# Output projection of a hybrid layer: a third head's contraction block as three rounded products

**Profile.** How to read it: one execution, slowest core, us unless ns; L and a number is a source line. 1 busy time by engine, 2 the same in 40 slices (tenths; PEclk the granted TensorE clock), 3 DMA queues, 4 the chain that set the end, 5 groups by cost and what they waited for, 6 DMA issues and landing times.

```text
span 994.3 us, 17577 instructions
## 1 busy us (share of the span) xinstructions
PE 966.9 (97%) x5670; PEld 775.8 (78%) x5671; DVE 712.1 (72%) x1148; ACT 444.1 (45%) x820; POOL 212.2 (21%) x240
## 2 busy tenths in 40 slices
PE   8999999999999999999999999997999999999996
PEld 4899998999999898799976677666676676767674
DVE  4544988157699943458976656688988888788888
ACT  4543211354321134769862323213646555554634
POOL 3020000000000000414451011002453444434414
PEclk7999999999999999999999999989999999999998
DMA  9964344323434313132265234456779999998857
GB/s 360 369 228 148 126 150 179 118 85 107 169 107 151 129 43 97 43 128 69 65 189 199 106 127 168 151 213 231 261 199 305 276 288 298 290 301 233 257 155 310
DMA packets 66399, 184.70 MB, mean 186 GB/s; under 512 B 9602, under 2 KB 22532, under 8 KB 66332
## 3 DMA queue, kind: packets, MB, share of 16 engines
q1 hardware_dynamic: 57060, 151.02, 43.2%
q0 software_dynamic: 7632, 27.79, 11.5%
q10 hardware_dynamic: 1648, 5.10, 1.3%
HBM read 149.73 MB, written 34.16 MB: 185 GB/s over the span
## 4 chain that ended last, share of the span: by engine, by line
PE 88%; DVE 5%; DMA 3%; ACT 1%; issue 1%; SPq 1%; POOLq 0%; ACTq 0%; POOL 0%; DVEq 0%
PE psum L1499 48%; PE psum L1396 27%; PE psum L1482 6%; PE psum L1773 2%; PE psum L1456 2%; DMA RA<-in_w_ada 1%; DMA RB<-in_w_exp 1%; PE psum L1614 1%; PE psum L1664 1%; PE psum L1389 1%; DMA RC<-in_w_out 1%; PE psum L1358 1%; PE psum L1797 1%; ACT RE L997 0%; PE psum L1654 0%
## 5 line engine op out<-in xcount | busy, mean ns | idle before, releaser
L1396 PEld LDWEIGHTS psum<-input_parts,weight_parts 128*128 128x128 f32 x1824 | 267.8, 188 | 15.5 <-issue 12.3
L1396 PE MATMUL psum<-input_parts,weight_parts 128*128 128x320 f32 x1824 | 275.4, 311 | 1.6 <-DVE input_parts L1929 1.6
L1013 ACT ACTIVATE weight_parts<-RW 128x1024 fp32r<-128x1024 f32 x46 | 48.6, 1057 | 207.2 <-PE psum L1396 161.5
L1499 PE MATMUL psum<-expert_parts,row_of_slot 128*128 128x512 f32 x404 | 133.9, 396 | 0.6 <-ACT row_of_slot L1272 0.6
L1936 DVE TENSOR_TENSOR weight_parts<-RW,weight_parts 128x1024 fp32r<-128x1024 f32 x46 | 56.3, 1224 | 92.9 <-ACT weight_parts L1013 92.5
L1499 PE MATMUL psum<-RB,RW 128*128 x216 | 97.9, 596 | 2.8 <-ACT heads_weight L1268 1.4
L1499 PEld LDWEIGHTS psum<-expert_parts,row_of_slot 128*128 128x128 f32 x404 | 75.7, 188 | 23.8 <-issue 8.4
L820 POOL TENSOR_TENSOR RE<-RE,RA 2x2048 f32<-2x2048 f32 x2 | 9.0, 4516 | 328.0 <-DMA RA<-in_b_ada 327.9
L1280 ACT ACTIVATE expert_parts<-RB 128x2048 fp32r x27 | 51.7, 1916 | 55.7 <-DVEq L2457 20.8
L1499 PEld LDWEIGHTS psum<-RB,RW 128*128 128x128 f32 x216 | 39.0, 191 | 43.0 <-issue 43.0
L1499 PE MATMUL psum<-expert_parts,heads_weight 128*128 128x512 f32 x164 | 67.9, 455 | 0.0
(11 more groups left out here) (410 smaller groups left out, 1754.2 us busy)
## 6 DMA issues: line engine op xcount, KB each, us to landing
RB<-in_w_exp SPq DMA_DIRECT2D x96, 512.0 KB, 8.1
RW<-in_w_in SPq DMA_DIRECT2D x46, 512.0 KB, 3.3
RW<-in_w_late SPq DMA_DIRECT2D x32, 512.0 KB, 4.3
RA<-in_w_ada SPq DMA_DIRECT2D x10, 512.0 KB, 13.4
RW<-gm_scratch SPq DMA_DIRECT2D x20, 256.0 KB, 3.5
h_scratch<-RE SPq DMA_DIRECT2D x10, 512.0 KB, 2.7
acc_scratch<-RA SPq DMA_DIRECT2D x10, 512.0 KB, 3.8
RB<-acc_scratch SPq DMA_DIRECT2D x10, 512.0 KB, 9.2
```

Source lines behind the costliest of these rows:

```text
L1013: nc.scalar.activation(spl[:, r, 0], raw[:, r], ACT.Copy).then_inc(whi_ok, 1)
L1396: last = nc.tensor.matmul(psum[:, 2 * r + g, 0:GW], spl[:, r, wv, k], hT[:, xv, k, g * GW:(g + 1) * GW], start=(k == 0 and wv == 0 and xv ...
L1499: return nc.tensor.matmul(out, lhsT, rhs, start=start, stop=stop, **kw_)
```

**Old kernel.**

- median of 3 runs: 995.36 us
- profiled execution, its own time: 996.12 us
- span of its profile: 994.3 us
- TensorE matmuls busy: 966.9 us (97%)
- TensorE weight loads busy: 775.8 us (78%)
- VectorE busy: 712.1 us (72%)
- ScalarE busy: 444.1 us (45%)
- granted TensorE clock, mean: 0.985

**Reference program.**

```python
mix = jnp.concatenate([fourier_mix(xa, w_fnet), conv_mix(xb, ...), out_c], axis=-1)
x = x + ga1 * (mix @ w_out)                       # the output projection
h = rmsnorm(x, g2) * (1.0 + sc2) + sh2
x = x + ga2 * moe(h, w_router, b_router, w_eg, w_eu, w_ed)   # grouped top-2 of 16 experts
return rmsnorm(x, final_g)
```

**Modification.** From tile 4 on block 6 (the third head) is also three rounded products. Its weight's high part goes where the gate row of the prompt was, its low part over the raw weight block 6, its activations' parts into another free stretch. ScalarE gets one copy of 128 x 1024 and one of 128 x 128 for each tile, VectorE one subtraction of each kind. The `half_ps` signal of tile 3 comes behind block 6 instead of block 5.

```diff
+        free_h = 10 * HT + 2 * D + 8 * NE * (NT - 3) + D
+        backp = slot_parts[:, free_h:free_h + 4 * P].rearrange("p (b v t) -> p b v t", b=2, v=2)
+        back_hi = slot_parts[:, (NSLOT + 10) * HT:(NSLOT + 10) * HT + D]
...
+        back_lo = row_of_slot[:, 2 * D:3 * D]
...
             act.wait_ge(mix_ok, NH * t + 2)
             nc.scalar.activation(headp[:, t % 2, 0], PT[:, h, QQ:QQ + 2, cols], ACT.Copy).then_inc(whi_ok, 1)
+            if t == MORE:
+                nc.scalar.activation(back_hi, wout(HK + 2), ACT.Copy).then_inc(whi_ok, 1)
+            act.wait_ge(mix_ok, NH * t + 3)
+            nc.scalar.activation(backp[:, t % 2, 0], PT[:, h, QQ + 2, cols], ACT.Copy).then_inc(whi_ok, 1)
...
+                if k == HK + 2 and t >= MORE and g != 1:
+                    pe.wait_ge(wlo_ok, back_split(t))
...
+                elif k == HK + 2 and t >= MORE:
+                    parts = backp[:, t % 2, 0], backp[:, t % 2, 1], back_hi, back_lo
...
-                if (k == HK - 1 or (k == HK + 1 and t == MORE - 1)) and g is None:
+                if (k == HK - 1 or (k == HK + 2 and t == MORE - 1)) and g is None:
                     last.then_inc(half_ps, 1)
...
             nc.vector.tensor_tensor(headp[:, t % 2, 1], PT[:, h, QQ:QQ + 2, cols], headp[:, t % 2, 0].bitcast(F32), ALU.subtract).then_inc(wlo_ok, 1)
+            dve.wait_ge(whi_ok, back_split(t))
+            if t == MORE:
+                nc.vector.tensor_tensor(back_lo, wout(HK + 2), back_hi.bitcast(F32), ALU.subtract).then_inc(wlo_ok, 1)
+            nc.vector.tensor_tensor(backp[:, t % 2, 1], PT[:, h, QQ + 2, cols], backp[:, t % 2, 0].bitcast(F32), ALU.subtract).then_inc(wlo_ok, 1)
```

More of the change, by code:

```diff
@@ L281, in program @@
     D_U = KD * 2 * FE
-    SPLIT0 = 2 * NCH + HK + NT - 1 + 2 + NT - MORE
+    SPLIT0 = 2 * NCH + HK + 3 * (NT - 1) - 2 * MORE + 5
     yb = RE[:, 0:2 * D].rearrange("p (b c) -> p b c", b=2)
@@ L476, in mix_split, with back_split @@
     def mix_split(t):
-        return 2 * NCH + (1 if t == 1 else HK + t if t <= MORE else HK + 2 * t - MORE + 2)
+        return 2 * NCH + (1 if t == 1 else HK + t if t <= MORE else HK + 3 * t - 2 * MORE + 3)
     def heads_split(t):
-        return 2 * NCH + HK + 2 * t - MORE + 3
+        return mix_split(t) + (3 if t == MORE else 1)
+    def back_split(t):
+        return 2 * NCH + HK + 3 * t - 2 * MORE + 5
     def wout_split(k):
```

**Predicted.** From tile 4 the output projection was taken as bound by TensorE alone, tile 8 by VectorE's routing. Stall 3.1, gains -1.2 and -0.3, routing +0.2 gave +1.8 us: 997.1 us, range 995.8 to 998.3.

**Outcome.** The edit cost 0.51% of the run time.

| | before | after |
|---|---|---|
| median of 6 runs | 995.67 us | 1000.57 us |
| lowest to highest | 994.94 to 997.34 | 998.65 to 1003.89 |
| profiled execution, its own time | 996.12 us | 998.65 us |
| span of its profile | 994.3 us | 996.9 us |
| granted TensorE clock, mean | 0.985 | 0.985 |

The ratio is 1.0051, 95% interval 1.0036 to 1.0066: 4.9 us slower. The forecast was 997.1 us, at most 998.3 us.

A forecast was written before the change was run, and what follows sets the result against it.

The forecast's parts named there:

- The stall: Passage from tile 3 to 4: TensorE, needing head_norm(5) for heads_back(5), waits for VectorE, a new stall of 3.1 us.
- The gain of a split block: Output projection from tile 4: a block costs about 1.4 us split, 1.72 us unsplit, saving some 0.3 us per tile.
- The small subtraction in VectorE's routing: VectorE's routing chain between tiles 7 and 9: the added small subtraction lengthens it by 0.2 us, an estimate.
- the sum, 3.1 - 1.2 + 0.2 - 0.3: Stall 3.1, less gains in tiles 4 to 7, plus small subtraction in routing, less tile 9's gain: +1.8 us.
- tile 8, which hides behind VectorE's routing: Output projection, tile 8: hidden behind VectorE's routing, which ends at 642.04 us; its gain is not counted in the sum.
- stall and gains alone: Output projection: stall 3.1 us, gains 1.2 us and 0.3 us, with 0.2 us for the small subtraction, sum +1.8 us.

**Why the prediction was right in its mechanism and short in its size.**

The forecast was 1.8 us slower; measured were 4.9 us, outside the range. The main cause of the loss is an order on VectorE. Its subtractions for tile 4 wait until tile 3 has read the weight block that one of them overwrites, and the head norm of tile 5 stands behind them; TensorE needs that norm at the end of tile 3. The change makes the subtractions wait for one block more (3.37 us, not 0.77 us) and adds two of them, so the norm came late and TensorE stood idle for 3.0 us. With that norm alone moved ahead of the subtractions, and every product, copy and subtraction of the change kept, the kernel took 994.86 us against 996.66 us before, 1.8 us faster (ratio 0.9981, 0.997 to 0.9992).

Point by point:

- The stall was forecast at 3.1 us and measured 3.01 us. The later signal put alone into the kernel before gave 1.67 us of it; the subtractions that come ahead of the norm give the rest.
- The gain of a split block was forecast at 0.3 us a tile; blocks 6 and 7 went from 3.44 to 3.11 us.
- The small subtraction in VectorE's routing was forecast at 0.2 us and took 0.20 us.
- The step that failed is the sum, 3.1 - 1.2 + 0.2 - 0.3: it counted the stall at its own length, as if TensorE went on behind it at full clock, and had no term for a lower clock. In the first trace the 54 matmuls behind the stall took 10.64 us instead of 9.25 us, at a granted clock of 0.52 (1.2 GHz, nearly) over the first 3 us, and tile 9's stretch 9.59 us instead of 8.20 us. The forecast also took tile 8, which hides behind VectorE's routing, as free of cost: its gain and the longer routing lengthened TensorE's wait in tile 9 from 1.23 to 1.77 us, behind which the clock fell in two traces of the changed kernel.
- The Trainium skill, "TensorE: Matmul & The Clock Gate", section "HAM oscillation — how this bites in real kernels", says of a kernel whose bursts of matmuls are split by waits that the waits put the clock back to its lower level, so that each next burst starts slow. The traces agree in part: in the projection the clock fell only behind waits, to 0.52 behind the 3.01 us one, but behind a wait just as long in a second execution it stayed at 1.00.

With TensorE kept busy through the same stall, by 24 products that nobody reads, the kernel took 998.59 us against 996.22 us before, while the plain changed kernel beside it took 1001.07 us: about half of the 4.9 us goes, though the norm comes no earlier. The intervals of the two ratios (1.0012 to 1.0042, 1.0035 to 1.0061) still touch: that the lower clock makes up the rest of the loss is likely but not shown, and how much it costs stays open. In its one trace, this kernel's projection took 1.95 us longer than before, close to the 1.8 us that had been forecast from stall and gains alone.

What stays open: a lower clock is not in every execution. A second trace of the changed kernel had the 3.01 us stall and then full clock, and its projection was 3.51 us longer than before where the first was 5.04 us longer. The spans of the first and the second profile are 2.6 and 2.3 us longer than before, less than the 4.9 us of the medians; both profiled executions were the fastest of their sets. In the first, 4.59 us of the loss still stood at the first products behind the routing; it started the projection 0.56 us earlier than the execution before and took 1.43 us less behind those products, in parts that the change leaves alone. What the slower executions lose, no trace here shows, and the mean granted clock that is on record for each does not tell: 0.985 for the changed kernel's 998.65 us and 0.987 for its 1003.89 us. Nor did the medians reward filling the wait in tile 9: 0.9984 with it and 0.9981 without, once the norm came first, so the low clock there is seen in traces but not shown as a part of the 4.9 us.

**What to carry to other kernels.**

When a part is written over data that is still being read, look at what stands behind it in that engine's queue: a wait that is harmless for its own consumer can hold an unrelated piece that another engine needs sooner, and the cheap cure is to issue that piece first. When a forecast has a new stall on TensorE of some microseconds, add a second term for the matmuls behind it, priced from rows at either clock, and widen the range for its coming and going. A gain in a tile that hides behind another engine is not free: it lengthens TensorE's wait there.

**What the runs showed of the hardware.**

- The same wait does not always have the same effect on the granted clock. Behind 3.01 us of idleness it was 0.52 over 572 to 575 us in one execution of the changed kernel and 1.00 in another. Behind 1.77 us in tile 9 it fell in both of these (0.57 and 0.64 over 646 to 650 us) and behind 1.76 us with the norm first (0.57 over 641 to 645 us), and it stayed at 1.00 in the kernel with 24 idle products behind tile 3 and none in tile 9. Behind 1.67 us, with the signal moved alone, and behind 1.23 us, before, it stayed at 1.00.
- The Trainium skill, "TensorE: Matmul & The Clock Gate", section "What's actually happening", says that the activity monitor runs freely, not in step with the kernel, so that the moment of a change depends on the run. That fits these pairs; no run here shows the monitor itself.
- A 128 x 512 f32 product started its successor after 0.86 us (3.44 us for two blocks of two halves), three rounded products took about 0.69 us (0.23 us from start to start): the split gains a fifth, not more.
